# Inverse roots of a linear-attention block: Ln and Exp on ScalarE replaced by Sqrt on ScalarE and a reciprocal on VectorE

**Profiler page.** The page is one execution under the profiler, slowest core; times in us unless marked ns, Lnnn a source line. Parts: engine busy times, 40 slices in busy tenths (PEclk is TensorE's granted clock), DMA queues, the critical chain, the costliest instruction groups (busy, mean ns, idle before and its releaser), DMA issues. The chain is left out here.

```text
span 3689.8 us, 55833 instructions
## 1 busy us (share of the span) xinstructions
PE 3027.8 (82%) x24939; PEld 2333.2 (63%) x24939; DVE 1296.0 (35%) x1858; ACT 946.4 (26%) x1541; POOL 778.5 (21%) x219
## 2 busy tenths in 40 slices
PE   5967786968766687777589898899779997969998
PEld 4745585957755432222267776677668876857887
DVE  3333445454543300000355555655431112341111
ACT  2122122232321210000225342533332222222221
POOL 2311121120200000000131232033024432423442
PEclk8988887988877799999789788988689998989999
DMA  5211201011012199999020121022022322222321
GB/s 198 66 46 35 78 4 49 4 49 50 3 72 74 81 427 426 427 427 374 0 82 24 46 69 57 12 69 69 23 68 92 101 85 66 96 64 80 101 94 57
DMA packets 168119, 391.60 MB, mean 106 GB/s; under 512 B 7953, under 2 KB 97784, under 8 KB 142520
## 3 DMA queue, kind: packets, MB, share of 16 engines
q1 hardware_dynamic: 166900, 384.64, 27.9%
q10 hardware_dynamic: 980, 3.40, 0.2%
HBM read 385.91 MB, written 2.10 MB: 105 GB/s over the span
## 5 line engine op out<-in xcount | busy, mean ns | idle before, releaser
L178 POOL TENSOR_TENSOR weight_ring_lo<-weight_ring,weight_hi 128x2048 fp32r<-128x2048 f32 (+1 forms) x144 | 658.4, 4574 | 2393.4 <-ACT weight_hi L167 2393.4
L167 ACT CAST weight_hi<-weight_ring 128x2048 fp32r<-128x2048 f32 (+1 forms) x144 | 270.8, 1883 | 860.9 <-PE mlp_o L212 256.3
L212 PE MATMUL mlp_o<-weight_hi,mlp_hid_hi 128*128 128x512 f32 x512 | 138.5, 393 | 9.8 <-issue 9.8
L2349 DVE TENSOR_TENSOR x<-x,mlp_o 128x512 f32<-128x512 f32 x64 | 44.0, 688 | 285.5 <-PE mlp_o L212 285.5
L203 PE MATMUL mlp_h<-latT_hi,weight_hi 128*128 128x512 f32 x512 | 130.0, 397 | 12.0 <-PEq L512 12.0
L212 PE MATMUL mlp_o<-weight_ring_lo,mlp_hid_hi 128*128 128x512 f32 x512 | 138.5, 393 | 0.0
L212 PE MATMUL mlp_o<-weight_hi,mlp_hid_lo 128*128 128x512 f32 x512 | 137.4, 390 | 0.0
L2334 DVE TENSOR_TENSOR mlp_hid<-mlp_hid,mlp_h 128x512 f32<-128x512 f32 x64 | 41.2, 685 | 272.5 <-ACT mlp_hid L2317 272.5
L203 PE MATMUL mlp_h<-latT_lo,weight_hi 128*128 128x512 f32 x512 | 128.6, 394 | 0.0
L1840 PE MATMUL moe_gu<-weight_ring,moe_xsT 128*64 128x512 f32 x232 | 104.5, 595 | 28.1 <-DMA weight_ring<-in_w_up 20.5
L203 PE MATMUL mlp_h<-latT_hi,weight_ring_lo 128*128 128x512 f32 x512 | 126.5, 389 | 0.0
(11 more groups left out here) (751 smaller groups left out, 6706.3 us busy)
## 6 DMA issues: line engine op xcount, KB each, us to landing
weight_ring<-in_mlp_w SPq DMA_DIRECT2D x64, 1024.0 KB, 5.1
weight_ring<-in_a_wqkv SPq DMA_DIRECT2D x36, 1024.0 KB, 4.8
weight_ring<-in_w_down SPq DMA_DIRECT2D x32, 1024.0 KB, 22.4
weight_ring<-in_w_gate SPq DMA_DIRECT2D x29, 1024.0 KB, 22.8
weight_ring<-in_w_up SPq DMA_DIRECT2D x29, 1024.0 KB, 20.7
weight_ring<-in_w_mod SPq DMA_DIRECT2D x24, 1024.0 KB, 7.7
weight_hi_spare<-in_w_gate SPq DMA_DIRECT2D x12, 1024.0 KB, 22.8
latT<-in_w_up SPq DMA_DIRECT2D x12, 1024.0 KB, 20.7
```

The lines of the kernel that those rows point to most:

```text
L167: self.nc.scalar.copy(self.view(self.hi[:, q % 2], p, True), self.view(self.slots[self.slot[p]], p, True)).then_inc(self.hi_ready, 1)
L178: self.nc.gpsimd.tensor_tensor(self.view(self.lo[:, s], p, True), self.view(self.slots[s], p, True), self.view(self.hi[:, q % 2], p, True) ...
L212: last = nc.tensor.matmul(dst, left(a, HK * r + k), right(b, k), start=(r + a + b + k == 0), stop=(r == 1 and a == 1 and k == HK - 1))
L2349: V.tensor_tensor(d, d, acc[j][:], ALU.add).then_inc(emptied, 1)
```

**Starting point.**

- time, median of 3 runs: 3707.37 us (3691.55 to 3709.43)
- profiled execution: its time / its span in the trace: 3691.55 us / 3689.8 us
- TensorE granted clock, mean over the span: 0.893 of full
- busy: TensorE / VectorE / ScalarE / GpSimd: 3027.8 / 1296.0 / 946.4 / 778.5 us
- the same from 440 to 600 us (the first head pair): 123.57 / 77.87 / 44.41 / 27.03 us

**Task.**

```python
def rwkv_prepare(u, w0, w2, a0, a2, g2, k_k, k_a, r_k):
    ...
    kk = heads(k * k_k)
    kk = kk / jnp.maximum(jnp.linalg.norm(kk, axis=-1, keepdims=True), 1e-12)
    k_mod = heads(k * (1.0 + (iclr - 1.0) * k_a))
    ...
    return (r, decay(wl_f, w0[0], w2[0]), decay(wl_b, w0[1], w2[1]), k_mod, v, -kk, kk * heads(iclr), g_f, g_b, bonus)

def rwkv_group_norm(y, w, b):
    mu = jnp.mean(y, axis=-1, keepdims=True)
    var = jnp.mean((y - mu) ** 2, axis=-1, keepdims=True)
    yn = ((y - mu) * lax.rsqrt(var + RWKV_GN_EPS)).reshape(y.shape[0], y.shape[1], -1)
    return yn * w + b
```

**Modification.** In `rwkv_prepare` ScalarE takes Sqrt of the sums of squares in the place of Ln and Exp with the factor -0.5. VectorE copies the sums out of PSUM without the lower bound of 1e-24, and after the root applies the bound of 1e-12 and a reciprocal, over 768 columns. In `rwkv_out` ScalarE takes Sqrt of each direction's variances in the place of Ln and Exp, and VectorE a reciprocal of each, over 512 columns.

```diff
@@ rwkv_prepare, ScalarE
             act.wait_ge(eps_done, 1)
-            nc.scalar.activation(sq[:], sq[:], ACT.Ln).then_inc(log_done, 1)
-            act.wait_ge(log_done, 1)
-            nc.scalar.activation(sq[:], sq[:], ACT.Exp, scale=-0.5).then_inc(root_done, 1)
+            nc.scalar.activation(sq[:], sq[:], ACT.Sqrt).then_inc(root_done, 1)
             exps(0)
             exps(1)
@@ rwkv_prepare, VectorE
             dve.wait_ge(sums_done, 1)
-            V.tensor_scalar(sq[:, lat], acc[6][:], 1e-24, None, ALU.max)
-            V.tensor_scalar(sq[:, ctx], acc[7][:, 0:TC], 1e-24, None, ALU.max).then_inc(eps_done, 1)
+            V.tensor_copy(sq[:, lat], acc[6][:])
+            V.tensor_copy(sq[:, ctx], acc[7][:, 0:TC]).then_inc(eps_done, 1)
...
             dve.wait_ge(root_done, 1)
+            step.link(dve, V.tensor_scalar(sq[:], sq[:], 1e-12, None, ALU.max))
+            step.link(dve, V.reciprocal(sq[:], sq[:]))
             step.link(dve, V.tensor_tensor(kk[:], kk[:], sq[:], ALU.mult))
             V.scalar_tensor_tensor(bn[:], kk[:], -1.0, ic[:], ALU.mult, ALU.mult).then_inc(keys_ready, 1)
@@ rwkv_out, ScalarE
             for d in range(2):
                 act.wait_ge(vared, d + 1)
-                nc.scalar.activation(rt[:, d], rt[:, d], ACT.Ln).then_inc(logged, 1)
-            for d in range(2):
-                act.wait_ge(logged, d + 1)
-                nc.scalar.activation(rt[:, d], rt[:, d], ACT.Exp, scale=-0.5).then_inc(rooted, 1)
+                nc.scalar.activation(rt[:, d], rt[:, d], ACT.Sqrt).then_inc(rooted, 1)
@@ rwkv_out, VectorE
             for d in range(2):
                 dve.wait_ge(rooted, d + 1)
+                step.link(dve, V.reciprocal(rt[:, d], rt[:, d]))
                 step.link(dve, V.tensor_tensor(yc[:, d], yc[:, d], rt[:, d], ALU.mult))
                 step.link(dve, V.tensor_scalar(yc[:, d], yc[:, d], col("lnx_w"), col("lnx_b"), ALU.mult, ALU.add))
```

More of the change, by code:

```diff
@@ L1013, in rwkv_prepare @@
     eps_done = sem(nm + "norm_sum_copied")
-    log_done = sem(nm + "norm_logged")
     root_done = sem(nm + "norm_rooted")
@@ L1441, in rwkv_out @@
     vared = sem(nm + "var_ready")
-    logged = sem(nm + "var_logged")
     rooted = sem(nm + "rooted")
```

**Forecast.** The prediction took VectorE's serial passes, for which TensorE waits, as the bound: 4 x (5.4 + 4.1) = +38 us on 3707 us, put a little under the sum at 3743 us, range 3724 to 3757; chance of slower 0.92.

**After the run.** Run time went up by 1.3%.

The kernel after takes 3747.47 us (median of 4 runs, 3742.62 to 3751.29), against 3699.86 us before in the same series: a ratio of 1.013, 95% interval 1.0107 to 1.0151. It is slower, by 48 us between these two medians. In the later runs the kernel before had a median of 3708.6 us over 21 runs (3689.35 to 3715.36); against that the loss is 39 us, or 41 us by all ten runs of the kernel after (3740.22 to 3752.03, median 3750.0). So single runs of one kernel lie up to 26 us apart, and the stages are compared in the traces.

The account below looks back on a forecast made before the run.

Parts of the forecast that it names:

- VectorE sets the end in both stages: Preparation and output stage: VectorE's passes follow one another while TensorE waits; TensorE starts the scan after 15.32 us of idleness.
- The price of a reciprocal: VectorE's new reciprocals: about 6.3 ns for each element, so 3.4 us for 512 and 5.0 us for 768.
- The rival, a long reciprocal at the rate of a multiplication: Reciprocal streams like the 0.95 us product: preparation +1.3 us, output -1.2 us, time stays 3708 us; chance of same 0.06.
- +5.4 us for each preparation: Preparation, per head pair: clamp 0.61 us plus reciprocal 5.0 us ahead of the keys, less some 0.3 us of later waiting.
- 0.61 us for the clamp: Preparation: a clamp over 768 elements on VectorE costs 0.61 us, as the like pass does.
- a later wait that would go: Preparation: some 0.3 us of later waiting goes, taken off the added clamp and reciprocal.
- The copy out of PSUM: Preparation: the copy that replaces VectorE's maximum should cost the same as that maximum.
- +4.1 us for each output stage: Output stage, per head pair: the 2.64 us wait for ScalarE goes, two reciprocals add 6.8 us.
- the four stages as alike: Output stage: the same +4.1 us was counted for each of the four head pairs.

**Why the prediction was right, and where its steps missed.**

The forecast was 3743 us, in a range of 3724 to 3757; measured were 3747.5 us. Two steps missed, and their errors were small or cancelled by luck.

**The main cause is the reciprocal on VectorE.** It takes 4.95 us over 768 columns and 3.35 us over 512, where a multiplication of the same 768 columns takes 0.96 us, and it stands in VectorE's serial chain, for which TensorE waits. With a cheap pass of 0.56 and 0.42 us that writes a constant in the place of each reciprocal, so that the inverse roots are left out, and all else of the change kept, the kernel takes 3706.4 us, like the kernel before with 3708.6 us (ratio 0.9999, interval 0.9979 to 1.002). With the change in the preparation alone it takes 3730.0 us, 0.6% more than before (interval 0.34 to 0.85%), in the output stage alone 3718.8 us, 0.31% more (0.12 to 0.51%).

**That VectorE sets the end in both stages: right, but for the last output stage (below).** In the preparation it had no idle time ahead of the product with the inverse norms (the Exp had ended at 455.54 us, the product began at 458.38), so taking an Ln or an Exp off ScalarE could bring nothing there, while everything added to VectorE delayed the scan: TensorE's idle time ahead of it went from 15.32 to 20.90 us. In the output stage VectorE did wait for ScalarE, 2.64 us, and the change won that back, but at the price of two reciprocals.

**The price of a reciprocal, read from two small ones: right.** 178 ns for 4 elements and 354 ns for 32 gave 5.0 and 3.4 us; 4.95 and 3.35 us were measured. The rival, a long reciprocal at the rate of a multiplication and so no loss of time, fell with these rows. The Trainium skill, page "VectorE: DVE Perf Modes", section "First, the fixed hardware budget", says that the reciprocal is an iterative divide with a repeat count. The trace agrees in so far as each element costs 6.25 ns here, against about 1.2 ns in the multiplication (0.96 us for 768).

**+5.4 us for each preparation, where 5.58 us came: one step failed.** The forecast added 0.61 us for the clamp (the pass with the lower bound of 1e-12) and 5.0 us for the reciprocal and took off 0.3 us for a later wait that would go; these terms make 5.3 and not 5.4. The copy out of PSUM takes 0.69 and 0.41 us, as the maximum did, so that step held. The wait, 0.31 us for the bonus sums, did go, but VectorE's product behind it became 0.40 us longer. The timeline shows that product and GpSimd's first product, which runs beside it, in the kernel before and then after:

```profile
460.41 1.80 POOL L1085 TENSOR_TENSOR rw_Kh<-rw_k,rw_ex 128x768 f32<-128x768 f32 x1 [50.76 <-DVE rw_ic L1115]
...
461.24 1.78 DVE L1125 TENSOR_TENSOR rw_Bh<-rw_ic,rw_ex 128x768 f32<-128x768 f32 x1
```

```profile
471.49 1.80 POOL L1082 TENSOR_TENSOR rw_Kh<-rw_k,rw_ex 128x768 f32<-128x768 f32 x1 [58.31 <-DVE rw_ic L1114]
...
471.93 2.18 DVE L1124 TENSOR_TENSOR rw_Bh<-rw_ic,rw_ex 128x768 f32<-128x768 f32 x1
```

In both kernels VectorE's product ends 0.8 us after GpSimd's (463.02 and 462.21 us before, 474.11 and 473.29 after), and GpSimd's begins only when VectorE's pass that finishes the keys (`rw_ic`) has ended. That fits an end set by GpSimd's product, so that an earlier start of VectorE's brought nothing; no run tried this by itself. From the start of the pass that finishes the keys to the scan's first matmul both kernels take 16.55 us. So the whole 5.58 us (clamp 0.55, reciprocal 4.95, gaps 0.08) reached TensorE.

**+4.1 us for each output stage: right in three pairs (4.04 us), the wrong mechanism in the fourth.** The prediction took the four stages as alike. In the last one GpSimd also subtracts for the coming projection, and in the kernel before the end of that subtraction, 1076.73 us, closed the stage, 4.4 us behind VectorE's last pass. By these times VectorE's growth of 4.0 us could have hidden there (an estimate; no run shows it). Instead the reciprocals pushed VectorE's scale-and-shift pass into that subtraction, and it took 4.60 in the place of 0.55 us. With the subtraction moved to the next stage the pass took 0.55 us again, and from the first variance to the closing sum VectorE took 13.74 in the place of 17.79 us. It is luck that the two errors nearly cancel: from the last pair's first variance to VectorE's first pass of the projection's stage it took 28.32 us, against 24.97 before, a loss of 3.35 us where 4.1 were forecast. These are the two rows in the kernel before and then after:

```profile
1061.12 0.69 DVE L1518 TENSOR_SCALAR rwo_rt<-rwo_p 128x512 f32<-128x512 f32 x1 [2.70 <-PE rwo_p L1481]
...
1086.09 1.23 DVE L1552 TENSOR_TENSOR post_mix_diag<-ident,post_gains 128x1024 f32<-128x1024 f32 x1 [13.74 <-PEq L2532]
```

```profile
1102.31 0.69 DVE L1513 TENSOR_SCALAR rwo_rt<-rwo_p 128x512 f32<-128x512 f32 x1 [2.31 <-PE rwo_p L1479]
...
1130.63 1.23 DVE L1548 TENSOR_TENSOR post_mix_diag<-ident,post_gains 128x1024 f32<-128x1024 f32 x1 [9.02 <-PEq L2528]
```

The measured terms give 4 x 5.58 + 3 x 4.04 + 3.35 = 37.8 us, where 38 us were forecast. So close a match is in part luck.

**What the sum does not hold.** From the start of the first preparation to the projection's stage the two profiled executions differ by 41.1 us (640.8 and 681.9), and over the span by 59 us. That is 3.3 us more than the sum: the four scans (each from its first matmul to VectorE's first pass of the output stage) took 5.2 us longer, the work at the start of the preparations 2.5 us less, and smaller pieces make up the rest. A rival cause is that TensorE comes back slower from its longer idleness ahead of a scan. The traces do not bear it out: with the change in the preparation alone the scans grew by 5.2 us too, but with the cheap passes, where TensorE idles only 16.51 us ahead of each, by 8.7 us, and that kernel is no slower than the kernel before. The granted clock in the scans is 0.91 to 0.93 in all of these executions. What lengthens the scans by these few us stays open. Most of what is left of the 59 us, 16 us, lies in the second half of the attention stage, which no changed line touches; the stretch is shown for the kernel before and then after (columns: stretch, its length, busy time of PE, PEld, DVE, ACT and POOL, granted TensorE clock, share of the DMA engines, GB/s):

```profile
2228.00:2620.00 392.00, 345.89 (x1744) 289.48 (x1744) 219.56 (x263) 152.63 (x331) 83.59 (x18) 0.86 0.14 49
2328.00:2378.00 50.00, 48.03 (x342) 36.98 (x343) 37.41 (x79) 33.07 (x75) 0.00 (x0) 0.97 0.01 1
```

```profile
2271.00:2679.00 408.00, 362.59 (x1744) 301.58 (x1744) 219.54 (x261) 152.68 (x331) 83.55 (x18) 0.82 0.14 47
2371.00:2421.00 50.00, 47.46 (x248) 35.40 (x244) 29.51 (x62) 23.89 (x54) 0.00 (x0) 0.72 0.00 1
```

The work is the same, 1744 matmuls, but in one 50 us piece the granted clock is 0.72 against 0.97. With the change in the preparation alone, and in the output stage alone, the same stretch took 390 us at 0.86, and with the cheap passes 389 us at 0.88. It took 408.6 us at 0.82 with the whole change and GpSimd's subtraction moved. Whether the later arrival favours the lower clock there, or both executions only fell so, stays open; it was not tried. The spread of the kernel before, 3689 to 3715 us, is no smaller.

**What to carry to other kernels.**

Before moving a pass from one engine to another, see which engine's list runs without gaps ahead of the point that the others wait for: in the preparation ScalarE's Ln and Exp of 0.84 us each cost nothing, since VectorE was not waiting for them, and one reciprocal of 4.95 us on VectorE cost all of itself. Price an operation by its slope between two sizes in the trace, not by its shape: a reciprocal cost five times a multiplication of the same tile. And where a stage is repeated, read its last instance by itself: other work may close it, and a delay can push a pass into that work.

**What the runs showed of the hardware.**

VectorE's scale-and-shift pass (128x512, SBUF to SBUF) did not share time with GpSimd's subtraction: started 0.6 us behind it, the pass took 4.60 us and not 0.55, in both kernels that had the two together, and 0.55 us in the one where the subtraction had been moved. The Trainium skill, page "SBUF — State Buffer", section "Who interferes with whom", says of VectorE's two-port modes, which `tensor_scalar` can enter, that whichever of the two engines issues first keeps their shared ports for its whole instruction and the other blocks. The trace agrees in its times, though it does not name the mode: VectorE's pass ended at 1118.62 us and GpSimd's, which had begun first, at 1118.33 us.

Removing Ln did not remove a table load from the preparation: Sqrt and the Exp behind it still cost one load each, 1.28 us, four times each over the kernel:

```profile
L1073 ACT ACT_TABLE_LOAD  x4: 1283/1283/1283, 455.3 to 957.4; - x4
...
L1064 ACT ACT_TABLE_LOAD  x4: 1283/1283/1283, 458.9 to 959.6; - x4
```
